# An fp32 rank product on raw operands, a new spread of the own-token units over the head steps, and side products ahead of those units

**Trace summary.** One profiled execution on the slowest core, in us unless ns is written; L12 is line 12 of the kernel. 1 busy time (PEld: TensorE's weight loads), 2 busy tenths in 40 slices (PEclk: granted clock), 3 DMA queues, 4 the chain that ended last, 5 costly groups with the idle time before them and its releaser, 6 DMA issues.

```text
span 905.5 us, 15194 instructions; the slowest of 8 cores (894.6 to 905.5 us)
## 1 busy us (share of the span) xinstructions
PE 798.8 (88%) x5465; PEld 523.0 (58%) x5465; DVE 408.8 (45%) x945; ACT 257.7 (28%) x417; POOL 57.3 (6%) x64
## 2 busy tenths in 40 slices
PE   1465899998989989999999999999999996999755
PEld 0031466554646667677767777676777773777210
DVE  1204115225656667888554455344556546332000
ACT  2226115216655722212123222212332212111100
POOL 1000010202111110000000000000000022400000
PEclk9997999998998999999999999999999998999885
DMA  8999999999899999999998686799999899999995
GB/s 257 332 337 335 323 325 333 279 312 330 251 323 330 317 322 316 297 308 310 333 288 311 204 290 215 269 324 321 316 340 333 290 322 322 282 342 342 340 321 211
DMA packets 39208, 277.41 MB, mean 306 GB/s; under 512 B 4752, under 2 KB 5088, under 8 KB 5856
## 3 DMA queue, kind: packets, MB, share of 16 engines
q1 hardware_dynamic: 37152, 268.71, 89.5%
q10 hardware_dynamic: 720, 4.21, 1.4%
q0 software_dynamic: 1264, 3.53, 1.3%
HBM read 276.17 MB, written 0.26 MB: 305 GB/s over the span
## 4 chain that ended last, share of the span: by engine, by line
PE 66%; DMA 23%; DVE 4%; ACT 3%; issue 2%; DVEq 1%; ACTq 1%; SPq 1%; POOL 0%; POOLq 0%
DMA raw<-weights 18%; PE bank L845 13%; PE bank L674 13%; PE bank L848 12%; PE bank L847 12%; DMA raw_late<-weights 4%; PE bank L709 2%; PE bank L651 2%; PE bank L699 2%; PE bank L694 2%; PE bank L718 2%; PE bank L695 1%; DMA cols<-cond_cols 1%; PE bank L819 1%; PE bank L659 1%
## 5 line engine op out<-in xcount | busy, mean ns | idle before, releaser
L845 PE MATMUL bank<-h_hi,w_hi 128*128 128x512 f32 (+1 forms) x640 | 246.4, 385 | 1.6 <-DVE w_lo L1241 1.5
L847 PE MATMUL bank<-h_lo,w_hi 128*128 128x512 f32 (+1 forms) x640 | 237.6, 371 | 0.0
L848 PE MATMUL bank<-h_hi,w_lo 128*128 128x512 f32 (+1 forms) x640 | 237.5, 371 | 0.0
L1241 DVE TENSOR_TENSOR w_lo<-raw,w_hi 128x1024 fp32r<-128x1024 f32 x76 | 92.2, 1224 | 198.9 <-ACT w_hi L981 198.5
L981 ACT ACTIVATE w_hi<-raw 128x1024 fp32r<-128x1024 f32 x76 | 79.8, 1057 | 312.2 <-DMA raw<-weights 215.6
L845 PEld LDWEIGHTS bank<-h_hi,w_hi 128*128 128x128 f32 x640 | 122.1, 191 | 54.4 <-issue 40.3
L848 PEld LDWEIGHTS bank<-h_hi,w_lo 128*128 128x128 f32 x640 | 121.3, 189 | 16.3
L847 PEld LDWEIGHTS bank<-h_lo,w_hi 128*128 128x128 f32 x640 | 121.8, 190 | 14.1
L674 PE MATMUL bank<-raw,small 128*32 128x512 f32 x256 | 43.8, 770 | 53.3 <-DMA raw<-weights 41.8
L674 PE MATMUL bank<-raw,h_own 128*32 128x512 f32 x616 | 77.9, 606 | 6.9 <-DMA raw<-weights 6.9
L674 PEld LDWEIGHTS bank<-raw,small 128*32 128x32 f32 x256 | 6.6, 120 | 79.2 <-issue 79.1
(11 more groups left out here) (265 smaller groups left out, 912.2 us busy)
## 6 DMA issues: line engine op xcount, KB each, us to landing
raw<-weights SPq DMA_DIRECT2D x211, 1024.0 KB, 10.9
b_state<-weights SPq DMA_DIRECT2D x21, 1024.0 KB, 11.3
raw_late<-weights SPq DMA_DIRECT2D x18, 1024.0 KB, 15.3
a_state<-weights SPq DMA_DIRECT2D x6, 1024.0 KB, 14.0
xs<-tokens ACTq DMA_DIRECT2D x4, 1024.0 KB, 23.7
e_state<-rows POOLq DMA_DIRECT2D x5, 256.0 KB, 8.5
e_state<-level_masks_b POOLq DMA_DIRECT2D x1, 448.0 KB, 9.3
b_state<-decay_weights POOLq DMA_DIRECT2D x6, 64.0 KB, 9.3
```

Source lines behind the costliest of these rows:

```text
L845: pe.matmul(dst, hi, h_hi[:, kt, first_slot:SLOTS], start=n < 2 * B_TILES and i == 0 or kt == 0, stop=False)
L847: pe.matmul(dst, hi, h_lo[:, kt, first_slot:SLOTS], start=False, stop=False)
L848: mm = pe.matmul(dst, lo, h_hi[:, kt, first_slot:SLOTS], start=False, stop=n < 2 * B_TILES and i == KT // 2 - 1 or kt == KT - 1)
L1241: dve.tensor_tensor(w_lo[half][:, :], raw[slot][:, half * (UNIT // 2):(half + 1) * (UNIT // 2)], w_hi[half][:, :].bitcast(F32), ALU.subtra ...
```

**Starting point.**

- time, median of 3 runs: 904.92 us (904.23 to 905.06)
- the profiled execution: 907.3 us, span of core 7 905.5 us (cores 894.6 to 905.5)
- PE busy: 798.8 us, 88% of the span
- DVE, ACT, POOL busy: 408.8, 257.7, 57.3 us
- DMA: 277.41 MB, mean 306 GB/s
- chain that ended last: PE 66%, DMA 23%, DVE 4%, ACT 3%
- idle of PE before own-token units, ended by a weight transfer (`raw`): 51.8 us, 30 times

**Reference program.**

```python
h = rms_norm(x, norm_g) * (1.0 + scale) + shift            # and the same for ctx
(a_q, a_i, a_ff, a_fb, a_g, b_q, b_k, b_v, b_rf, b_rb, b_g, m_a, m_b) = split(einsum('bld,dn->bln', h, w_in))
f_f = lb + (1 - lb) * sigmoid(a_ff)                        # a_fb alike
o_a = bidirectional_scan(heads(a_q), heads(1 - f_f), heads(1 - f_b), heads(a_i), log(f_f), log(f_b), states)
lf_bf = log_sigmoid(einsum('blr,rk->blk', b_rf, gk_w[0]) + gk_b[0]) / 16     # b_rb alike
o_b = bidirectional_scan(heads(b_q) * 256**-0.5, kb, kb, heads(b_v), heads(lf_bf), heads(lf_bb), states)
o_a = group_rms_gate(o_a, 16, a_norm_g, a_g); o_b = group_rms_gate(o_b, 4, b_norm_g, b_g)
y = sigmoid(m_a) * (o_a @ w_pa) + sigmoid(m_b) * (o_b @ w_pb)
x = rms_norm(x + gate * (y @ w_out), final_norm_g)
```

**Patch.** Three things are changed.

1. The rank product takes raw fp32 operands (`wr_raw`, and `xT`, the fp32 hidden) instead of split ones: 16 matmuls, in four column strips that each sum every fourth row tile, in two halves (one at the first key half, one in the `bq` units). The four partial sums are folded by the matmuls of `rankT`, against `fold` in place of the identity. `rank_weights` is loaded at the start, and the split of it goes. Later writers of the region wait for the product.
2. Steps 6 to 11 have three units each, and steps 21 to 26 (those with `g` sums) have four.
3. In steps 8 to 39 both key halves come first, then the side products, then all the step's units; ScalarE takes its side work ahead of a group's output.

```diff
@@ -78,28 +78,32 @@
 M_HEAD = FIRST_UNIT["aq"]
-PER_STEP = 3
 K_STEPS = B_TILES + 2 * A_HEADS
-
-LONG_STEPS = range(6, 12)
-STEP_UNITS, _u = [], M_HEAD
-for _k in range(K_STEPS):
-    STEP_UNITS.append(list(range(_u, _u + PER_STEP + (_k in LONG_STEPS))))
-    _u += len(STEP_UNITS[-1])
-REST_UNITS = list(range(_u, len(M_UNITS)))
-
-LEFT = FIRST_UNIT["ai"] - _u
-LEFT_PER_LEVEL = -(-LEFT // (A_LEVELS + 1))
-KEY_HALVES = B_TILES // 2
-
-HALVES_AT = [KT + i for i in (4, 7, 10, 12, 14, 16, 18, 19)]
-KEYS_COME = [KT + i for i in (1, 7, 11, 16)]
 OUT_STEP = 3
 LEV_STEP = OUT_STEP + B_TILES
 UNPERM_STEP = LEV_STEP + B_LEVELS + 2
 G_STEP = UNPERM_STEP + 1
 G_PER_STEP = 3
 G_STEPS = -(-KT // G_PER_STEP)
+
+
+def units_in(k):
+
+    return 4 if G_STEP <= k < G_STEP + G_STEPS else 3
+
+
+STEP_UNITS, _u = [], M_HEAD
+for _k in range(K_STEPS):
+    STEP_UNITS.append(list(range(_u, _u + units_in(_k))))
+    _u += len(STEP_UNITS[-1])
+REST_UNITS = list(range(_u, len(M_UNITS)))
+
+LEFT = FIRST_UNIT["ai"] - _u
+LEFT_PER_LEVEL = -(-LEFT // (A_LEVELS + 1))
+KEY_HALVES = B_TILES // 2
+
+HALVES_AT = [KT + i for i in (4, 7, 10, 12, 14, 16, 18, 19)]
+KEYS_COME = [KT + i for i in (1, 7, 11, 16)]
 STREAM, USED_UP = [], []
@@ -373,7 +377,7 @@
         wr_raw = region_e.take(KT * 2 * RANK)
-        r_raw = wr_raw[0:2 * RANK, :]
+        r_raw = wr_raw
         region_e.at = 0
...
@@ -562,11 +566,12 @@
             sp.wait_ge(out_saved, 32)
-        CONSTS, LATE_CONSTS = 4, 7
+        CONSTS, LATE_CONSTS = 4, 6
         @block.gpsimd
         def _(pool):
             for dst, src in ((ident[:, :], ident_d), (lbl, lb_d), (b_col, b_col_d), (g_col, g_col_d)):
                 pool.dma_start(dst, src).then_inc(consts, 16)
+            pool.dma_start(wr_raw, wr_d).then_inc(wr_here, 16)
             def own_hidden(part):
@@ -577,7 +582,7 @@
             pool.wait_ge(m_used, 2 * KT - RING)
-            for dst, src in ((wr_raw, wr_d), (bgk, bgk_d), (sel, sel_d), (mask_a[:, :], mask_a_d),
+            for dst, src in ((bgk, bgk_d), (sel, sel_d), (mask_a[:, :], mask_a_d),
                              (lm_a[:, :, :], lm_a_d), (perm[:, :, :], perm_d),
@@ -585,6 +590,7 @@
             pool.wait_ge(h_done, KT)
+            pool.wait_ge(rank_done, 2)
             pool.drain()
@@ -725,10 +731,11 @@
                     pe.wait_ge(rank_read, 1)
+                    pe.wait_ge(fold_here, 16)
                     bank = bank_free(pe, step)
                     for t in range(TILES):
-                        mm = pe.transpose(bank[:, t * 2 * RANK:(t + 1) * 2 * RANK], r_raw[:, t * P:(t + 1) * P],
-                                          ident[0:2 * RANK, 0:2 * RANK])
+                        mm = pe.matmul(bank[:, t * 2 * RANK:(t + 1) * 2 * RANK], r_raw[:, t * P:(t + 1) * P],
+                                       fold[:, 0:2 * RANK], start=True, stop=True)
                     mm.then_inc(done_of(step), 1)
@@ -850,6 +857,16 @@
                 mm.then_inc(half_used, 1)
+            def rank_half(part):
+
+                pe.wait_ge(wr_here, 16)
+                pe.wait_ge(h_hi_done, (part + 1) * KT // 2)
+                for kt in range(part * KT // 2, (part + 1) * KT // 2):
+                    j = kt % 4
+                    mm = pe.matmul(ps["a"][j * 2 * RANK:(j + 1) * 2 * RANK, :], wr_raw[:, kt * 2 * RANK:(kt + 1) * 2 * RANK],
+                                   xT[:, kt, :], start=kt < 4, stop=kt >= KT - 4)
+                mm.then_inc(rank_done, 1)
+
             XT_AT = 8
@@ -859,6 +876,8 @@
                     key_half(n, ps_k[n % 2][:, :], 0)
+                    if n == 0:
+                        rank_half(0)
                 group_unit(u)
@@ -878,20 +897,11 @@
                 group_unit(u)
-            pe.wait_ge(wr_done, 1)
+            rank_half(1)
+            for u in rest[2:]:
+                group_unit(u)
             pe.wait_ge(late_consts, 16 * LATE_CONSTS)
-
             pe.wait_ge(part_done, B_TILES)
-            for kt in range(KT):
-                pe.wait_ge(h_done, kt + 1)
-                at = slice(kt * 2 * RANK, (kt + 1) * 2 * RANK)
-                pe.matmul(ps_k[1][0:2 * RANK, :], w_hi[1][:, at], h_hi[:, kt, :], start=kt == 0, stop=False)
-                pe.matmul(ps_k[1][0:2 * RANK, :], w_hi[1][:, at], h_lo[:, kt, :], start=False, stop=False)
-                mm = pe.matmul(ps_k[1][0:2 * RANK, :], w_lo[1][:, at], h_hi[:, kt, :], start=False, stop=kt == KT - 1)
-                if kt == KT - 1:
-                    mm.then_inc(rank_done, 1)
-                if kt in (KT - 5, KT - 1):
-                    group_unit(rest[-1 if kt == KT - 1 else -2])
             def decays_of(k):
@@ -905,16 +915,14 @@
                 dst = bank[:, 0:SLOTS - first_slot]
-                if k == 1:
-                    pe.wait_ge(rank_read, 1)
-                elif 2 <= k < B_TILES + 2:
+                if 2 <= k < B_TILES + 2:
                     pe.wait_ge(bk_read, k - 1)
                 elif k >= B_TILES + 2:
                     pe.wait_ge(k_read, k - B_TILES - 1)
                 if k < B_TILES:
                     key_half(B_TILES + k, dst, 1)
                     for n, u in enumerate(STEP_UNITS[k]):
-                        if n == 2:
+                        if n == len(STEP_UNITS[k]) - 1:
                             decays_of(k)
@@ -922,12 +930,12 @@
                             decays_of(k)
-                        middle = len(STEP_UNITS[k]) // 2
-                        for u in (STEP_UNITS[k][middle:] if half else STEP_UNITS[k][:middle]):
-                            group_unit(u)
                 for step in side_steps(k):
                     if step[0] != "z":
                         side(step)
+                if k >= B_TILES:
+                    for u in STEP_UNITS[k]:
+                        group_unit(u)
             hidden_turned("ga", 0)
@@ -974,8 +982,6 @@
                 w = arrived(act, ("K", k))
-                if n == B_TILES + 1:
-                    act.wait_ge(rank_done, 1)
                 if n >= 2:
@@ -1016,6 +1022,8 @@
                 act.wait_ge(half_used, n + 1)
+                if n == 0:
+                    act.wait_ge(rank_done, 1)
                 act.activation(k_part[n], ps_k[n % 2][:, :], ACT.Copy).then_inc(part_done, 1)
@@ -1049,12 +1057,11 @@
             act.wait_ge(late_consts, 16 * LATE_CONSTS)
-            act.activation(w_hi[1][:, 0:KT * 2 * RANK], wr_raw, ACT.Copy).then_inc(wr_hi_done, 1)
             split_hi(B_TILES)
-            act.wait_ge(rank_done, 1)
+            act.wait_ge(rank_done, 2)
             for to, at in SIDE_BY_SIDE:
-                mm = act.activation(r_raw[:, to], ps_k[1][0:2 * RANK, at], ACT.Copy)
+                mm = act.activation(r_raw[:, to], ps["a"][:, at], ACT.Copy)
             mm.then_inc(rank_read, 1)
@@ -1196,10 +1203,10 @@
                     keys_in(k - 1)
+                for step in (side_steps(k - 1) if k else []):
+                    side(step)
                 if k - 1 in ends:
                     group_out(ends[k - 1])
-                for step in (side_steps(k - 1) if k else []):
-                    side(step)
             def turned_in(kt):
@@ -1306,16 +1313,13 @@
                         split_lo(n + 1)
-            dve.wait_ge(wr_hi_done, 1)
             dve.wait_ge(late_consts, 16 * LATE_CONSTS)
-            dve.drain()
-            dve.tensor_tensor(w_lo[1][:, 0:KT * 2 * RANK], wr_raw, w_hi[1][:, 0:KT * 2 * RANK].bitcast(F32),
-                              ALU.subtract).then_inc(wr_done, 1)
             split_lo(B_TILES)
             split_lo(B_TILES + 1)
             dve.tensor_scalar(bgk_neg, bgk, -1.0, None, ALU.mult).then_inc(bgk_neg_done, 1)
             dve.wait_ge(own_done, 2)
+            dve.wait_ge(rank_done, 2)
             dve.memset(ext[0][:, FF_L - OWN:FF_L], 0.0)
```

More of the change, by code:

```diff
@@ L80 @@
 M_HEAD = FIRST_UNIT["aq"]
-PER_STEP = 3
 K_STEPS = B_TILES + 2 * A_HEADS
-LONG_STEPS = range(6, 12)
+OUT_STEP = 3
+LEV_STEP = OUT_STEP + B_TILES
+UNPERM_STEP = LEV_STEP + B_LEVELS + 2
+G_STEP = UNPERM_STEP + 1
+G_PER_STEP = 3
+G_STEPS = -(-KT // G_PER_STEP)
+def units_in(k):
+    return 4 if G_STEP <= k < G_STEP + G_STEPS else 3
 STEP_UNITS, _u = [], M_HEAD
 for _k in range(K_STEPS):
-    STEP_UNITS.append(list(range(_u, _u + PER_STEP + (_k in LONG_STEPS))))
+    STEP_UNITS.append(list(range(_u, _u + units_in(_k))))
     _u += len(STEP_UNITS[-1])
@@ L96 @@
 KEYS_COME = [KT + i for i in (1, 7, 11, 16)]
[L97 to L102, removed]
 STREAM, USED_UP = [], []
@@ L462, in build_program @@
         h32_done, h_hi_done, h_done, own_done = sem("h32_done"), sem("h_hi_done"), sem("h_done"), sem("own_done")
-        wr_hi_done, wr_done = sem("wr_hi_done"), sem("wr_done")
+        wr_here = sem("wr_here")
         m_used, m_read = sem("m_used"), [sem("m_read0"), sem("m_read1")]
```

**Predicted.** From the rank product to the end of the head steps, TensorE was taken as the bound, the weight stream close behind. 904.9 less 9 us, with small change beside it, gave 896.5 us, range 890 to 903 us.

**After the run.** Run time went up by 5.8%.

The changed kernel takes 960.67 us (959.68 to 961.3, 4 runs) against 904.99 us before: 1.058 of it (95% interval 1.053 to 1.064). That is slower by 56 us, where 896.5 us, within 890 to 903 us, was forecast. Some executions of a kernel show a lower granted clock on one die and take longer (one of the kernel before took 971.4 us, with four cores at 0.83 to 0.86): the ratios here leave them out, the times given are medians of all.

A forecast was written before the change was run, and what follows sets the result against it.

The forecast's parts named there:

- almost nothing or up to 1 us: Steps 8 to 39: the predicted gain from putting side products ahead of the units.
- The spread: Takes transfers out before and just after 290 us, puts them where DMA share is 0.72; only makes room.
- The price of a unit: Own-token units, wherever placed: each was said to cost TensorE 0.48 us, the same in both places.
- The 9 us forecast: Rank product from 161.7 us: about 11 us of matmuls become 1.9 us; the 9 us saved arrive whole at the end.
- spent on waiting, as forecast: Around 193 us: TensorE, come early, waits longer for a unit's weights, perhaps 6 or 7 us more.
- paid back later: Up to 290 us: that waiting is regained from 5 us of idle transfers and four waits of 3.9 us.
- The slower side: Bunched units make next keys' weights late: 0.5 us in some 25 steps, 12.5 us, about 908 us; slower had chance 0.08.

**Why the prediction was wrong.**

**Main cause.** The kernel is 5.8% slower because, in the six steps with `g` sums, the side products of TensorE now stand ahead of the units that free the weight ring, while ScalarE and VectorE serve those side products only after splitting the next step's keys, which come through that same ring. TensorE waits for a 0.6 us copy; the copy waits behind a split that waits for the fifth 1 MB transfer since the last units; the DMA, its five slots full, then waits for the units that stand behind TensorE's wait. In each such step the transfers and the `g` products run one after the other instead of together: 27 us a step in place of 17, and 58 us for the six. Of this, 40 us is idle TensorE (41 us against 1; the trace puts 44 us of waits down to that copy, some in overlap with running matmuls). The other 18 us is TensorE being busy longer: some 14 us by the clock (granted 0.83; with the same matmuls at 1.00 it was busy 107.8 us and not 121.7), the rest by the six units added to these steps. With TensorE's order left as it was, and only ScalarE and VectorE reading the `g` results before they split keys, 1.0582 of the time before became 1.0085. That edit touches neither the amount of work nor TensorE's program, so it shows the cause by itself. With the old order put back and the rest of the change kept, the ratio was 0.9962.

**The step that failed.** The prediction gave the side products ahead of the units "almost nothing or up to 1 us". That was argued from TensorE's program alone: same matmuls, other order. It looked at who waits for whom on TensorE, not at what the copies stand behind on ScalarE. The trace of before had the warning. The split of the next keys waited for its transfer there as well, 215.6 us in all on ScalarE. That cost TensorE almost nothing in the six `g` steps (1.2 us of waits for these copies), as it had run and freed its units before it came to the `g` products. The effect of the order with the old spread was 3.9% (the kernel with the fp32 product and this order, but the old spread, took 1.038 of the time before, against 0.999 with the product alone).

**The spread.** It was said only to make room where transfers are short and to cost nothing where the DMA share was 0.72. With side products last that holds: product and spread took 0.9962. With side products first, the added fourth unit makes the next keys the last of five transfers and not the third of four: they are split 20.1 and not 12.5 us after the first of these is issued. The loss over the six steps grows from 25 to 58 us. Neither part alone has that cost, so adding parts up could not have shown it.

**The price of a unit.** The prediction took 0.48 us, reading the 16 records that took 1.9 us as sixteen matmuls. One fp32 matmul leaves two records in this trace: 77 units of four matmuls show as 616. So a unit is 0.93 us and the six added to the `g` steps should cost 5.6 us; when the side products came last, those steps took 5.1 us more (109.5 against 104.4). The rank product is 3.8 us in all: 1.9 us at 96 us, in a part where TensorE waits for transfers anyway (41.8 us of such waits up to 140 us, before), and 1.9 us in place of the 11 us at 161 us. That the 9 us saved at that place equal the 9 forecast is luck: the product was priced at half, and half of it had moved away.

**The rank product.** The 9 us forecast were wrong as a gain at the end. The read of the keys of step 8 does start 9.0 us earlier in the changed kernel (8.9 by the medians of the eight cores). But that took the spread as well: by 192 us the head start was down to 1.1 us, and it came back only with the spread, in which steps 6 and 7 need one transfer less each. It was spent on waiting, as forecast, but mostly at another place: 4.8 us of it right behind the product, at 165 to 170 us, where TensorE stood for the split weights of the next key half, which landed only at 167.5 us. Product and spread together gained 0.4% (3.4 us) at the end; the product alone 0.1%, within its uncertainty. The step that failed is "paid back later": the 5 us of idle transfers and the 3.9 us of waits before 290 us were counted as TensorE's to win, while with the product alone TensorE still waited 4.4 us for transfers there.

**The slower side.** The prediction named one slot-related way to a slower end, keys that land late after a bunch, with 0.5 us of waiting in each of some 25 steps and a time of 908 us. The new order does cost about 1% beside the large loss: with the units put first in the six `g` steps alone, 1.0057 of before is left, against 0.9962 with side products last everywhere. Most of it stands in steps 8 to 21, which take 197.9 us in the changed kernel against 190.0 before. In steps 27 to 39 the same order gains 3 us: 158.6 to 158.9 us in each kernel with side products first there, 162.0 us in each with side products last. No run shows why; the prediction had allowed it 1 us at most. In the changed kernel, waits of 6.7 us for decayed keys from VectorE, 4.6 us for scores and 2.4 us for split weights stand in steps 8 to 21, where the kernel before had 3.0, 0 and 1.5. No run took those waits apart. The wait that the prediction named, for keys not yet split, is 2.4 us of this and not 12.5. The large loss was elsewhere, 10 us a step in six steps, and had another path, through ScalarE's order.

**What to carry to other kernels.**

Before moving work ahead of the instructions that free a ring's slots, follow each wait of the moved work to the engine that serves it, and read what that engine does first. If its next instruction in front waits for a transfer of that ring, the two form a loop that serializes the kernel without deadlocking it. One cure is the serving engine's order: read the results first, split the next weights after; in this kernel it gave back 5.0 of 5.8%. Putting the side products last again gave back all of it. Where TensorE is busy without a gap, look at the DMA share beside it before a saved matmul is counted: here some 9 us taken off TensorE at one place were worth 0.1% at the end (not told from nothing): right behind the saved work TensorE waited 3.8 us for the next keys' weights, which were still on their way or being split.

**What was not expected of the hardware.**

An fp32 matmul leaves two records: 16 records are two own-token units of four matmuls, and take 1.9 us; the 16 matmuls of the fp32 rank product leave 32. A count of records therefore needs the program beside it. Waiting was also dearer than the waits alone: 41 us of idle TensorE brought some 14 us of longer matmuls with them, eight records of a `g` product taking 1.91 us after a wait and 1.06 us otherwise.
